# A projection of split-float products: k and v by seven block products in place of eight, half of the tokens at a time

## The diff under test

One level of Strassen's algorithm (in the form of Winograd) is applied to k and v. The tokens are held a half (8 tiles, 4 pairs) at a time. In a "fold", one half of the tokens and one group of 512 columns, the even and odd tile of a pair and the two halves of the contraction are the four blocks of the left factor, and two halves of the contraction and two of the columns (256 each) those of the right one. VectorE makes four sums of blocks of x for each pair (S1 to S4, once for each half of the tokens) and four sums of blocks of weights for each fold (T1 to T4); each sum is split into high and low parts as before. TensorE runs seven products for each pair, each of 4 blocks of the contraction, three passes, 256 columns. The results are put together in part in PSUM, and in part by copies by ScalarE (keep) and sums by VectorE (join). The order of the phases is v, k, k, v on the first half of the tokens, q, q, z, z, then v, k, k, v on the second. The first of the twelve phases is computed as before. The weights of k and v are loaded and converted once for each half of the tokens. A fold has 28 slots, one for each product of each pair, and every engine's queue is written slot by slot. Some of the loads for the attention come later.

```diff
-IN_GROUPS = [("v", 0), ("k", 0), ("q", 0), ("k", 1), ("q", 1), ("v", 1), ("z", 0), ("z", 1)]
 IN_COLS = {("q", 0): 0, ("k", 0): 512, ("v", 0): 1024, ("q", 1): 1536, ("k", 1): 2048, ("v", 1): 2560, ("z", 0): 3072, ("z", 1): 3584}
+PHASES = [("v", 0, 0), ("k", 0, 0), ("k", 1, 0), ("v", 1, 0), ("q", 0, 1), ("q", 1, 1), ("z", 0, 1), ("z", 1, 1),
+          ("v", 0, 1), ("k", 0, 1), ("k", 1, 1), ("v", 1, 1)]
+PLAIN_PHASES = [f for f, (kind, _, _) in enumerate(PHASES) if f == 0 or kind in "qz"]
+QUARTERED = [("k", 0), ("k", 1), ("v", 0), ("v", 1)]
 ...
+        def factor(half, product, p):
+            if product in (0, 1):
+                return parts_at(A[0, product][p])
+            if product == 6:
+                return parts_at(A[1, 1][p])
+            return s_parts(half, p, {2: "S2", 3: "S1", 4: "S3", 5: "S4"}[product])
 ...
+        def region(product, p):
+            return acc[:, p, 0:GW] if product % 2 == 0 else acc[:, 4 + p % 2, p // 2 * GW:(p // 2 + 1) * GW]
 ...
+            def keep(fold, name, p):
+                half = half_of(fold)
+                product, odd, out = {"P1": (0, 0, p1_kept[:, p % 2]), "V": (2, 0, result(p, 2)), "P5": (3, 1, result(p, 3)),
+                                     "C21": (6, 1, result(p, 1))}[name]
+                act.wait_ge(prod, prod_no(fold, product, p))
+                act.wait_ge(inverted, inverted_no(half, 2 * p + odd))
+                if name == "P1" and (fold > 0 or p >= 2):
+                    act.wait_ge(joined, joined_no(fold, "C11", p - 2) if p >= 2 else joined_no(fold - 1, "C11", p + 2))
+                if name == "V":
+                    wait_slot_free(act, fold, p, 1)
+                if name == "C21":
+                    wait_slot_free(act, fold, p, 0)
+                t = tile_of(half, 2 * p + odd)
+                act.activation(out, region(product, p), ACT.Copy, scale=inv[:, t:t + 1]).then_inc(kept, 1)
 ...
+            def make_s(half, p):
+                seq, even, odd = S_ORDER.index((half, p)), 2 * p, 2 * p + 1
+                if half == 0 and p < 2:
+                    dve.wait_ge(slab_gained, KT)
                 else:
+                    dve.wait_ge(gained, max(GAINED.index((half, even)), GAINED.index((half, odd))) + 1)
+                tmp = [s_temp(half, p, which) for which in range(2)]
+                done = 4 * seq
+                dve.tensor_tensor(tmp[0], x_of(half, odd, 0), x_of(half, odd, 1), ALU.add).then_inc(s_made, 1)
+                dve.wait_ge(s_made, done + 1)
+                dve.tensor_tensor(tmp[1], tmp[0], x_of(half, even, 0), ALU.subtract).then_inc(s_made, 1)
+                dve.tensor_tensor(x_of(half, odd, 0), x_of(half, even, 0), x_of(half, odd, 0), ALU.subtract).then_inc(s_made, 1)
+                dve.wait_ge(h_lo_made, plain_split_no(half, even, 1))
+                dve.wait_ge(s_made, done + 2)
+                dve.tensor_tensor(x_of(half, even, 1), x_of(half, even, 1), tmp[1], ALU.subtract).then_inc(s_made, 1)
 ...
+            def make_t(f, which):
+                o, done = raw_order[f], 4 * FOLDS.index(f)
+                b11, b21, b22, b12 = (w_raw[:, o[pos]] for pos in range(4))
+                if which == 3:
+                    for pos in (2, 3):
+                        dve.wait_ge(w_loaded[o[pos]], 16 * (f + 1))
+                    dve.tensor_tensor(b12, b22, b12, ALU.subtract).then_inc(t_made, 1)
+                if which == 2:
+                    wait_w_lo(dve, base[f])
+                    dve.wait_ge(t_made, done + 1)
+                    dve.tensor_tensor(b11, b12, b11, ALU.add).then_inc(t_made, 1)
+                if which == 4:
+                    wait_w_lo(dve, base[f] + 1)
+                    dve.wait_ge(t_made, done + 2)
+                    dve.tensor_tensor(b21, b21, b11, ALU.subtract).then_inc(t_made, 1)
+                if which == 1:
+                    wait_w_lo(dve, base[f] + 2)
+                    dve.wait_ge(t_made, done + 3)
+                    dve.tensor_tensor(b11, b22, b11, ALU.subtract).then_inc(t_made, 1)
 ...
+            def join(fold, name, p):
+                half = half_of(fold)
+                product, odd, other, out = {"C11": (1, 0, p1_kept[:, p % 2], result(p, 0)), "C22": (4, 1, result(p, 3), result(p, 3)),
+                                            "C12": (5, 0, result(p, 2), result(p, 2))}[name]
+                dve.wait_ge(prod, prod_no(fold, product, p))
+                dve.wait_ge(kept, kept_no(fold, {"C11": "P1", "C22": "P5", "C12": "V"}[name], p))
+                if name == "C11":
+                    wait_slot_free(dve, fold, p, 0)
+                t = tile_of(half, 2 * p + odd)
+                dve.scalar_tensor_tensor(out=out, in0=region(product, p), scalar=inv[:, t:t + 1], in1=other,
+                                         op0=ALU.mult, op1=ALU.add).then_inc(joined, 1)
 ...
+                put_gain_in_slabs()
+                keep_means(0)
+                put_gain_in(0, 6)
+                make_a_lo(0, 6)
+                sum_squares(0, 6)
+                put_gain_in(0, 7)
+                make_a_lo(0, 7)
+                sum_squares(0, 7)
+                make_s(0, 0)
+                make_s_los(0, 0)
+                keep_means(1)
+                make_s(0, 1)
+                make_t(1, 3)
+                make_s_los(0, 1)
+                keep_means(2)
+                make_t(1, 2)
+                make_s(0, 2)
+                make_s_los(0, 2)
 ...
+            def fold_slot(fold, s):
+                f = FOLDS[fold]
+                kind, before = PHASES[f][0], PHASES[f - 1][0]
+                if s in (2, 4, 6, 8):
+                    join(fold, "C11", s // 2 - 1)
+                if s in (17, 19, 21, 23):
+                    join(fold, "C22", (s - 17) // 2)
+                if s in (18, 20, 22, 24):
+                    join(fold, "C12", (s - 18) // 2)
+                if before == "k":
+                    if s == 1:
+                        make_n_lo(job_no(f - 1, 3, 1))
+                    if s in (3, 5, 7, 9):
+                        make_n_lo(job_no(f - 1, (s - 3) // 2, 0))
+                    if s in (0, 2, 4):
+                        sum_heads(job_no(f - 1, 1 + s // 2, 0))
+                    if s in (1, 3, 5):
+                        normalise(job_no(f - 1, 1 + s // 2, 0))
+                if kind == "k":
+                    if s in (23, 25, 27):
+                        make_n_lo(job_no(f, (s - 23) // 2, 1))
+                    if s in (19, 21, 23, 25):
+                        sum_heads(job_no(f, (s - 19) // 2, 1))
+                    if s in (20, 22, 24, 26):
+                        normalise(job_no(f, (s - 20) // 2, 1))
+                    if s == 26:
+                        sum_heads(job_no(f, 0, 0))
+                    if s == 27:
+                        normalise(job_no(f, 0, 0))
+                if s == 0:
+                    make_t(f, 4)
+                if s == 3:
+                    make_t(f, 1)
+                if f + 1 in FOLDS and s in (24, 25):
+                    make_t(f + 1, 27 - s)
 ...
+            def wait_region_free(fold, product, p):
+                if product == 0:
+                    if fold == 0:
+                        pe.wait_ge(v_staged, max(i for i in range(8) if i % ACCS == p) + 1)
+                    elif fold == TURNING + 1:
+                        pe.wait_ge(gated, max(sub for sub in range(12) if sub % ACCS == p) - 6 + 1)
+                    else:
+                        pe.wait_ge(kept, kept_no(fold - 1, "C21", p))
+                if product == 1:
+                    if p >= 2:
+                        pe.wait_ge(joined, joined_no(fold, "C11", p - 2))
+                    elif fold == 0:
+                        pe.wait_ge(v_staged, 5)
+                        pe.wait_ge(rooted, 8)
+                    elif fold == TURNING + 1:
+                        pe.wait_ge(gated, 4)
+                        pe.wait_ge(rooted, len(MEANS))
+                    else:
+                        pe.wait_ge(joined, joined_no(fold - 1, "C12", p + 2))
+                if product == 2:
+                    pe.wait_ge(kept, kept_no(fold, "P1", p))
+                if product == 3:
+                    if p >= 2:
+                        pe.wait_ge(kept, kept_no(fold, "P5", p - 2))
+                    else:
+                        pe.wait_ge(joined, joined_no(fold, "C11", p + 2))
+                if product == 4:
+                    pe.wait_ge(kept, kept_no(fold, "V", p))
+                if product == 5:
+                    if p >= 2:
+                        pe.wait_ge(joined, joined_no(fold, "C12", p - 2))
+                    else:
+                        pe.wait_ge(kept, kept_no(fold, "P5", p + 2))
+                if product == 6:
+                    pe.wait_ge(joined, joined_no(fold, "C22", p))
 ...
+            def fold_slot(fold, s):
+                f, half = FOLDS[fold], half_of(fold)
+                product, p = at_slot(s)
+                n = base[f] + product
```

(161 more changed lines are left out.)

1185 lines of the change are left out of this document (739 added, 446 removed).

## The computation

```python
xn = rms_norm(x, mix_norm_g)             # 2048 x 1024
y = xn @ w_in                            # v, k: all tokens; q, z: own tokens
# per head of 64, for q and k: rms_norm over the head, times a gain
```

## The kernel as it stood

| | before |
|---|---|
| median of 3 executions | 884.4 us |
| the profiled execution, its own time | 882.08 us |
| its span on the slowest core | 880.2 us |
| TensorE busy | 849.4 us (96%) |
| VectorE busy | 475.8 us (54%) |
| ScalarE busy | 431.9 us (49%) |
| GpSimd busy | 165.1 us (19%) |
| granted TensorE clock, mean of the cores | 0.997 to 0.999 |
| bytes moved | 119.56 MB, mean 136 GB/s |

### Profiler output for the unedited kernel

How to read it: one execution, slowest core, us unless ns; L and a number is a source line. 1 busy time by engine, 2 the same in 40 slices (tenths; PEclk the granted TensorE clock), 3 DMA queues, 4 the chain that set the end, 5 groups by cost and what they waited for, 6 DMA issues and landing times. The chain is left out here.

```text
span 880.2 us, 14059 instructions; the slowest of 8 cores (877.8 to 880.2 us)
## 1 busy us (share of the span) xinstructions
PE 849.4 (96%) x5350; PEld 715.6 (81%) x5350; DVE 475.8 (54%) x1018; ACT 431.9 (49%) x770; POOL 165.1 (19%) x157
## 2 busy tenths in 40 slices
PE   4999999999999999999999999999989999999997
PEld 3788888888788888888776888877669999989887
DVE  4676434344434423000249999788746569657842
ACT  4454433234422343112357676777767455546641
POOL 0111310024200142002431232331120212104100
PEclk9999999999999999999999999999999999999999
DMA  6476242226522266576337335545135554536301
GB/s 160 150 198 178 79 120 96 87 92 205 159 82 86 83 184 196 172 227 199 119 76 242 107 104 172 188 163 162 50 90 148 144 144 144 158 106 193 121 1 48
DMA packets 70418, 119.56 MB, mean 136 GB/s; under 512 B 6304, under 2 KB 49488, under 8 KB 67920
## 3 DMA queue, kind: packets, MB, share of 16 engines
q1 hardware_dynamic: 70352, 118.67, 44.8%
HBM read 89.27 MB, written 29.38 MB: 135 GB/s over the span
## 5 line engine op out<-in xcount | busy, mean ns | idle before, releaser
L169 PE MATMUL p_acc<-p_w_hi,h_hi 128*128 128x512 f32 x608 | 242.1, 398 | 13.0 <-DVE p_w_lo L740 11.6
L171 PE MATMUL p_acc<-p_w_hi,h_lo 128*128 128x512 f32 x608 | 237.4, 391 | 0.0
L170 PE MATMUL p_acc<-p_w_lo,h_hi 128*128 128x512 f32 x608 | 237.1, 390 | 0.0
L169 PEld LDWEIGHTS p_acc<-p_w_hi,h_hi 128*128 128x128 f32 x608 | 114.6, 189 | 37.2 <-DVE p_w_lo L740 11.6
L171 PEld LDWEIGHTS p_acc<-p_w_hi,h_lo 128*128 128x128 f32 x608 | 114.4, 188 | 24.2
L170 PEld LDWEIGHTS p_acc<-p_w_lo,h_hi 128*128 128x128 f32 x608 | 114.7, 189 | 22.2
L518 POOL TENSOR_TENSOR p_w_lo<-p_w_raw,p_w_hi 128x1024 fp32r<-128x1024 f32 x27 | 65.5, 2432 | 283.3 <-ACT p_w_hi L581 283.3
L1220 ACT ACTIVATE d_w_t<-d_turn 128x384 f32<-128x384 f32 (+1 forms) x120 | 62.2, 542 | 55.3 <-PE d_turn L1359 55.2
L1346 PE MATMUL l_banks<-k,q 64*128 64x512 f32 (+2 forms) x480 | 66.7, 395 | 3.5 <-DVE k_neg_top L1294 2.3
L1470 DVE TENSOR_TENSOR w_lo<-w_raw,w_hi 128x1024 fp32r<-128x1024 f32 x44 | 53.5, 1220 | 19.7 <-ACT w_hi L1465 19.5
L810 DVE SCALAR_TENSOR_TENSOR p_n_parts<-p_n_turn,p_g_tab,p_n_parts 128x256 fp32r<-128x256 f32 (+1 forms) x60 | 23.8, 443 | 74.1 <-ACT p_n_parts L607 74.1
(11 more groups left out here) (236 smaller groups left out, 1532.1 us busy)
## 6 DMA issues: line engine op xcount, KB each, us to landing
w_raw<-in_w_rest SPq DMA_DIRECT2D x46, 512.0 KB, 4.8
k<-k_parts SPq DMA_DIRECT2D x16, 1024.0 KB, 11.1
p_w_raw<-in_w_in SPq DMA_DIRECT2D x31, 512.0 KB, 5.2
k_parts<-p_n_parts SPq DMA_DIRECT2D x44, 256.0 KB, 2.5
v_rows<-p_v_stage SPq DMA_DIRECT2D x32, 256.0 KB, 3.7
v<-v_rows SPq DMA_DIRECT2D x8, 1024.0 KB, 8.7
k_z<-in_x_columns SPq DMA_DIRECT2D x12, 512.0 KB, 5.4
k_parts<-last_parts SPq DMA_DIRECT2D x20, 256.0 KB, 2.5
```

Source lines behind the costliest of these rows:

```text
L169: pe.matmul(out, left[0], right[0], start=first, stop=False)
L170: pe.matmul(out, left[0], right[1], start=False, stop=False)
L171: return pe.matmul(out, left[1], right[0], start=False, stop=last)
```

## Forecast, written ahead of the run

TensorE was taken to bound the first projection: 884.4 - 28 (matmuls) + 9 (folds of k) + 4 (first fold) + 1 (handover) = 870 us. With lateness partly absorbed, 868 us was expected, 856 to 882 in 8 of 10.

## On the chip

Run time went up by 5.6%.

| | before | after |
|---|---|---|
| median time | 884.1 us (4 executions) | 932.6 us (4 executions, 931.05 to 936.24) |
| ratio after / before | | 1.0561, 95% interval 1.0546 to 1.0575 |
| span on the slowest core | 880.2 us | 930.2 us |
| TensorE busy | 849.4 us (96%) | 849.5 us (91%) |
| VectorE busy | 475.8 us | 626.4 us (67%) |

The account below looks back on a forecast made before the run.

Parts of the forecast that it names:

- the price of VectorE's lateness: First projection: VectorE's 31 us of work fits a k fold's 39.5 us on average, but runs some 3 us late at the turn.
- the folds of k: Turn to the next fold: TensorE waits for normalised rows and joins, 2 to 3 us at each of four, 9 us.
- the first fold: Start of the first fold: sums of x for three pairs stand ahead of the first join, put at 4 us.
- the handover to the attention: Border from the projection to the attention, with later loads: costs about 1 us.
- The matmuls saved: Halves of k or v: 336 narrow matmuls (39.5 us) replace 192 wide (43.5 us), 4.0 us less in each of seven, 28 us.
- Its aside: Seven halves of k or v: a narrow column is 4% dearer, or the saving would be 36 us.
- The strongest way to the other side: VectorE's and ScalarE's in-order queues delay each other; TensorE loses over 4 us in each of seven folds, 10 elsewhere; about 892 us.
- The chance of 0.12 for slower: Whole kernel: chance 0.12 of being slower, against 0.85 for faster and 0.03 for within 0.2%.

## Afterwards

### Why the prediction was wrong

The forecast was 868 us, faster by 16; the kernel with the seven products took 932.6 us against 884.1, slower by 48.5. TensorE, which had run through the first projection with 3.7 us of waits behind its start, now waits 59.6 us there and loses 14.3 us more at half clock, against 22.5 us of matmuls saved. The main cause, 30 of the 48.5 us, is GpSimd: its subtractions for the low parts of the weights hold up VectorE's operations with two inputs in SBUF, by 44 us in all. With fills of about the same length in place of the subtractions, and all of VectorE's work kept, the kernel took 903.1 us. Of the 19 us that are left, 11 go when the sums of x are cut to an eighth as well (891.8 us).

The step of the prediction that failed is the price of VectorE's lateness. Its sum had 9 us of waits at the folds of k, 4 at the first fold and 1 at the handover to the attention, 14 in all, and nothing for the opening, for the q and z phases, or for the clock. Measured were 55.9 us of new waits and 14.3 at half clock.

**The matmuls saved.** The prediction took 336 narrow matmuls for 192 wide ones, at 0.118 us and 0.227 us, 28 us over seven folds. (Its aside that narrow columns at the price of wide ones would save 36 us is a slip: by its own numbers it is 38.) The count is right and the clock and the weight loads did not spoil it, but a slot of 12 takes 1.44 us, 0.120 us each: 3.2 us in each fold, 22.5 us in all. The pitch of a narrow matmul was right to 2%, and this cost a fifth of the gain, since the gain is the small difference of two large terms.

**The failed step at the folds of k.** The prediction added up VectorE's operations in a fold of k at the durations of the kernel before, found 31 us of 39.5, and priced the lateness at 2 to 3 us in each of four folds, 9 in all. The place was right. That the size came near (11.3 us more before the transposes) is luck, as the reason was another: it was to come from the amount of VectorE's work, and with GpSimd filling in place of subtracting, and that work unchanged, 2.2 us of waits were left there. The normalisation, which read PSUM before, reads SBUF now; it took 0.88 us on the mean in the changed kernel, and 0.69 with the subtractions replaced. The durations were taken from the first 400 us of the kernel before, where no two-input operation of VectorE met a subtraction of the weights, and did not hold where they met. Later in the same trace seven were held up by an operation of GpSimd: one took 3.42 us in place of 1.28, six took 1.38 in place of 0.55.

**The same step, where it was not looked at.** Beside the transposes the waits grew by 44.6 us, where the sum had 5. On the slowest core the first fold waited 4.0 us, as much as the sum had, but not for a join behind the sums of x: GpSimd could form a low part of its weights only when it was through with the means, which VectorE handed to it late. What had no price is the opening, and the q and z phases, where the old tiles give way to the new half: 9.0 us in the opening, since the means of the first tiles stood far back in VectorE's queue and a bank could not be emptied without them; 6.1 us for the first tiles of the second half, which came late; 7.0 and 4.7 us for z's banks, which ScalarE could not empty until VectorE was through the gains and low parts of the new tiles and, for the second, their sums. Work off the critical path on average was put, in an in-order queue, ahead of small steps on it. With the sums of x cut to an eighth and the subtractions left, the kernel took 922.2 us and the 7.0 us stayed; with both taken away it took 891.8 us and both waits for z's banks were gone.

**The clock.** The sum had no term for it, as the rows of before stood at full clock. With each wait of 3.9 us or more behind the start of the projection TensorE was granted 1.2 in place of 2.4 GHz for 7 to 14 us, six times on the slowest core, 54.6 us in all; waits of 1.4 us and less were not followed by it. This cost 14.3 us. The Trainium skill, "TensorE: Matmul & The Clock Gate", in "HAM oscillation — how this bites in real kernels", describes a kernel in which the clock is throttled again at each long wait, and the work behind the wait starts at half clock. The trace agrees, with these six stretches.

**The handover to the attention.** Priced at 1 us. The first scores waited 3.9 us for the load of k, which was issued at 461.9 us and landed at 474.8; in the kernel before it had landed 54 us ahead of them. The border took 3.0 us in place of 1.0. Both are part of the 44.6. The stretch behind the border grew by 1.9 us.

**The strongest way to the other side** was put at 892 us, with two engines making each other late. That two engines would is right, but the pair was VectorE and GpSimd, not VectorE and ScalarE, and that the kernel takes 891.8 us with the blocking and most of the sums out of the way is chance. The chance of 0.12 for slower was far too small.

The Trainium skill, "SBUF — State Buffer", in "Who interferes with whom", states that VectorE with two SBUF inputs contends with a GpSimd instruction that reads SBUF, not with one that only writes it, and that the contention is an exclusive lock. All three parts can be seen here: 31 operations made longer by subtractions, none by 177 fills, and a delay that lasts to the end of the subtraction, of at most 2.2 us behind whole ones and 0.56 us behind quarters of them.

What stays open: what an earlier place for the means in the opening is worth in the time of the kernel (934.0 us, ratio 1.049 to 1.061, no difference that could be measured, though the attention began 5.8 us earlier on the six cores with an undisturbed clock), and the price of the waits left at the borders of the halves one by one. They were not taken away singly. With the blocking and most of the sums gone the kernel is still 1.0% slower than before: the 22.5 us saved by the seven products do not pay for the 24.9 us of waits and the 5.6 at half clock that are left, as the queues are ordered here. Whether another order would make them pay was not tried.

### What to carry to other kernels

Where a change moves work from PSUM to SBUF operands on VectorE, or adds two-input operations there, look at what GpSimd does at that time: durations from a trace where the two don't overlap are too short, and cutting GpSimd's operation into pieces gives part of it back (10 us here). In a trace the blocking shows as operations of one form with two lengths, not as waits. Price an arithmetic saving against TensorE's waits at the borders of the stages, where a single small step late in an in-order queue costs its wait and then again some us at half clock, and not by the busy shares of the engines within a stage. Where the gain is a small difference of two large terms, 2% on a pitch is a fifth of it.

### What the runs showed of the hardware that was not expected

- A `tensor_tensor` of VectorE with both inputs in SBUF (0.69 us for 512 columns, 1.22 us for 1024) was recorded with up to 2.85 and 3.44 us when it began while GpSimd was subtracting, and ended 0.55 or 1.08 us behind the subtraction's end; those that had begun first kept their length. GpSimd's own mean hardly rose (2.43 us before, 2.53 after). 52 operations of VectorE with an operand in PSUM that overlapped such subtractions took at most 0.49 us.
- 177 fills of GpSimd over the same addresses, 0.95 us each, made no operation of VectorE longer, though 85 of the sensitive ones overlapped them.
- The pitch of a 256-column matmul of this kind, with weights reloaded each time, was 0.120 us, against 0.227 us for 512 columns.
